# A two-layer encoder trunk: 16 ring slots, tables made on chip, a last sum in two banks

## The diff under test

- The ring has 16 slots. The low parts of a split chunk are written over the chunk itself, `w_lo` is gone, and every slot is loaded again only when its products are done. Chunk 4 is no longer split.
- The identity and the pooling's bands are made on the chip by GpSimd from VectorE's memsets; masks are one column for each 64 keys; the rotation tables hold the cosines once. What is left of the constants comes with x in one transfer. The final gain is loaded as two rows and spread by TensorE.
- Buffers of the mixer share space. The halo rows (the 64 before the 128) are computed in other column groups: keys and values in two halves, the pooling's input in quarters of 32 columns.
- The last sum is made in two PSUM banks of 256 columns, with the residual added by an identity product; ScalarE sums the squares from PSUM while it makes them, and takes the root with the mean folded in. The last chunk comes in two. The result leaves in parts of 320 and 192 columns from two engines.

```diff
-SLOTS = 12
-HI_SLOTS, LO_SLOTS = 3, 2
+SLOTS = 16
+HI_SLOTS = 3
...
-            for t in (HT // 2 - 1, HT - 1):
-                add((l, "down", 0), "w_ffn_down", (t,), both)
+            add((l, "down", 0), "w_ffn_down", (HT // 2 - 1,), both)
+            for c in range(0, BANK, BANK // 2):
+                add((l, "down", 0), "w_ffn_down", (HT - 1,), [(c, BANK // 2), (BANK + c, BANK // 2)])
...
-PLAIN = [0, 1, 2, 3] + [...]
+PLAIN = [0, 1, 2, 3, 4] + [...]
...
-        ring = tile("ring", [P, SLOTS, SLOT])
+        ring_at = end[0]
+        ring = [tile(f"ring{i}", [P, SLOT]) for i in range(SLOTS)]
+        ring_lo = [tile(f"ring_lo{i}", [P, SLOT], F32R, at=ring_at + 4 * SLOT * i) for i in range(SLOTS)]
         w_hi = tile("w_hi", [P, HI_SLOTS, SLOT], F32R)
-        w_lo = tile("w_lo", [P, LO_SLOTS, SLOT], F32R)
...
                 if n >= SLOTS:
-                    if n - SLOTS in SPLIT:
-                        sp.wait_ge(lo_ready, SPLIT.index(n - SLOTS) + 1)
-                    else:
-                        sp.wait_ge(products, n - SLOTS + 1)
+                    sp.wait_ge(products, n - SLOTS + 1)
                 if n == SLOTS + 1:
                     sp.wait_ge(e_done, 1)
...
+                if n == 0:
+                    sp.dma_start(xe[:], x_extra).then_inc(xe_in, 16)
+                if n == 8:
+                    sp.dma_start(poolw[:], pool_w).then_inc(poolw_in, 16)
+                if n == DONE[0, "ffn_both", 5] + SLOTS - 1:
+                    for strip in range(4):
+                        sp.dma_start(bias[32 * strip:32 * strip + 1], gate_bias[strip:strip + 1, 1, :]
+                                     ).then_inc(rows_in, 16)
+                    for h in range(2):
+                        sp.dma_start(fgain[32 * h:32 * h + 1], final_gain[h:h + 1]).then_inc(rows_in, 16)
-            for h in range(2):
-                sp.dma_start(fgain[h * HALF:(h + 1) * HALF], final_gain[h:h + 1].to_broadcast([HALF, BANK])
-                             ).then_inc(fgain_in, 16)
...
-            act.dma_start(con[:, 0:C_FIRST], consts[:, 0:C_FIRST]).then_inc(first_in, 16)
-            act.dma_start(xe[:], x_extra).then_inc(xe_in, 16)
-            act.dma_start(con[:, C_FIRST:], consts[:, C_FIRST:]).then_inc(con_in, 16)
...
@@ ScalarE, the end
-                act.wait_ge(s["x_done"], h + 1)
-                nc.scalar.activation(sq[:, half], xf[:, half], ACT.Square).then_inc(s["squared2"], 1)
+                act.wait_ge(products, LAST + h + 1)
+                nc.scalar.activation(sq[:, half], psum[:, B_SUM[h], 0:BANK // 2], ACT.Square, accum_out=ss[:, h:h + 1]
+                                     ).then_inc(s["squared2"], 1)
+            act.wait_ge(s["folded"], 2)
+            nc.scalar.activation(ms[:], psum[:, B_FOLD, 0:1], ACT.Sqrt, bias=eps[:], scale=1.0 / D_MODEL
+                                 ).then_inc(s["rooted2"], 1)
             act.wait_ge(s["inverse2"], 2)
-            root(rstd[:], inv[:]).then_inc(s["rooted2"], 1)
+            act.wait_ge(weighted, 2)
+            move(mix[:, LEFT:BANK], final[:, LEFT:BANK], rstd[:]).then_inc(s["x_done"], 1)
+            act.wait_ge(s["x_done"], 1)
+            act.dma_start(out[:, LEFT:BANK], mix[:, LEFT:BANK]).then_inc(out_sent, 16)
...
@@ TensorE, the halo rows and the last sum
-                        nc.tensor.matmul(psum[0:HALF, B_E, 0:2 * KV_WIDTH], eT[:, k, :], wkv[:, k, :],
-                                         start=k == 0, stop=k == KT - 1)
                         for h in range(2):
-                            mm = nc.tensor.matmul(psum[EXTRA[h], B_E, 0:POOL_WIDTH // 2], eT[:, k, HALF - QUARTER:HALF],
-                                                  wu[:, k % 4, h * POOL_WIDTH // 2:(h + 1) * POOL_WIDTH // 2],
-                                                  start=k == 0, stop=k == KT - 1)
+                            nc.tensor.matmul(psum[h * HALF:(h + 1) * HALF, B_E, 0:KV_WIDTH], eT[:, k, :],
+                                             wkv[:, k, h * KV_WIDTH:(h + 1) * KV_WIDTH], start=k == 0, stop=k == KT - 1)
+                        for g in range(N_GROUPS):
+                            mm = nc.tensor.matmul(psum[EXTRA[g], B_EXT, 0:P], eT[:, k, HALF - QUARTER:HALF],
+                                                  wu[:, k % 4, g * P:(g + 1) * P], start=k == 0, stop=k == KT - 1)
...
+                    def add_down(k, tile_of, halves=(0, 1)):
+                        for c in halves:
+                            for h in range(2):
+                                mm = nc.tensor.matmul(psum[h * HALF:(h + 1) * HALF, B_SUM[c], 0:BANK // 2], hidden_half(k),
+                                                      tile_of(h, c), start=False, stop=k == HT - 1)
+                        return mm
+                    pe.wait_ge(s["hT_ready"], len(ffn) - 1)
+                    for c, half in enumerate(HALVES):
+                        nc.tensor.matmul(psum[:, B_SUM[c], 0:BANK // 2], ident, xf[:, half], start=True, stop=False)
...
@@ GpSimd, the bands (cut)
+            nc.gpsimd.affine_select(ident[:], ones[:], [[-1, P]], ALU.is_equal, 0.0, base=0, channel_multiplier=1
+                                    ).then_inc(ident_ready, 1)
...
+            for h, part in enumerate((own_rows, rows_before)):
+                band = pool_main[part, :, part]
+                nc.gpsimd.affine_select(band, band, [[0, N_GROUPS], [1, HALF]], ALU.is_ge, 0.0, base=0,
+                                        channel_multiplier=-1).then_inc(band_step, 1)
+                for g in range(N_GROUPS):
...
+                    mm = nc.gpsimd.affine_select(band, band, [[-1, HALF]], ALU.is_ge, 0.0, base=reach,
+                                                 channel_multiplier=1)
...
+            for g in range(N_GROUPS):
+                mm = nc.gpsimd.tensor_tensor(pool_main[:, g, :], pool_main[:, g, :], ident, ALU.subtract)
+            mm.then_inc(band_ready, 1)
...
@@ VectorE, the low parts and the end
-                if j >= LO_SLOTS:
-                    dve.wait_ge(products, SPLIT[j - LO_SLOTS] + 1)
-                nc.vector.tensor_tensor(w_lo[:, j % LO_SLOTS, 0:WIDTHS[n]], ring[:, n % SLOTS, 0:WIDTHS[n]],
+                nc.vector.tensor_tensor(ring_lo[n % SLOTS][:, 0:WIDTHS[n]], ring[n % SLOTS][:, 0:WIDTHS[n]],
                                         w_hi[:, j % HI_SLOTS, 0:WIDTHS[n]].bitcast(F32), ALU.subtract
                                         ).then_inc(lo_ready, 1)
...
-            dve.wait_ge(products, DONE[1, "down", 0])
-            for half in HALVES:
-                nc.vector.tensor_tensor(xf[:, half], psum[:, B_DOWN[0], half], xf[:, half], ALU.add
-                                        ).then_inc(s["x_done"], 1)
+            dve.wait_ge(fgain_ready, 1)
             for h, half in enumerate(HALVES):
                 dve.wait_ge(s["squared2"], h + 2)
-                row_sum(ss[:, h:h + 1], sq[:, half]).then_inc(s["summed2"], 1)
-            dve.wait_ge(s["folded"], 2)
-            mean(ms[:], psum[:, B_FOLD, 0:1]).then_inc(s["mean_sq2"], 1)
-            dve.wait_ge(s["mean_sq2"], 2)
-            nc.vector.reciprocal(inv[:], ms[:]).then_inc(s["inverse2"], 1)
-            dve.wait_ge(fgain_in, 32)
+                nc.vector.tensor_tensor(final[:, half], psum[:, B_SUM[h], 0:BANK // 2], fgain[:, half], ALU.mult
+                                        ).then_inc(weighted, 1)
             dve.wait_ge(s["rooted2"], 2)
-            for half in HALVES:
-                nc.vector.scalar_tensor_tensor(mix[:, half], xf[:, half], rstd[:], fgain[:, half], ALU.mult, ALU.mult
-                                               ).then_inc(s["x_done"], 1)
+            nc.vector.reciprocal(rstd[:], ms[:]).then_inc(s["inverse2"], 1)
+            dve.wait_ge(s["inverse2"], 2)
+            dve.wait_ge(weighted, 2)
+            nc.vector.tensor_scalar(mix[:, 0:LEFT], final[:, 0:LEFT], rstd[:], None, ALU.mult).then_inc(normed, 1)
```

More of the change, by code:

```diff
@@ L30 @@
 QUARTER = CHUNK // 2
-EXTRA = [slice(HALF + h * QUARTER, HALF + (h + 1) * QUARTER) for h in range(2)]
+EXTRA = [slice(g * QUARTER, (g + 1) * QUARTER) for g in range(N_GROUPS)]
 PAIRS = 4
@@ L55 @@
 C_PART = C_SINK + DEPTH * PAIRS
[L56 to L61, removed]
+C_MASK = C_PART + 4
+C_ROPE = C_MASK + 4
+C_COUNT = C_ROPE + 2 * TURN
+C_ALL = C_COUNT + N_GROUPS * REACH
 STRIPS0 = [(i * BANK, min(BANK, D_FF - i * BANK)) for i in range(-(-D_FF // BANK))]
@@ L136, with trunk @@
 DONE = {label: n + 1 for n, (label, _) in enumerate(CHUNKS)}
-PLAIN = [0, 1, 2, 3] + [n for n, (label, _) in enumerate(CHUNKS) if label in ((0, "ffn_gate", 0), (0, "ffn_up", 0))][0:2]
+LAST = len(CHUNKS) - 2
+PLAIN = [0, 1, 2, 3, 4] + [n for n, (label, _) in enumerate(CHUNKS) if label in ((0, "ffn_gate", 0), (0, "ffn_up", 0))][0:2]
 SPLIT = [n for n, (label, _) in enumerate(CHUNKS) if label[0] == 0 and n not in PLAIN]
-def trunk(nc, x_main, x_extra, stream, consts, pool_w, gate_bias, final_gain, out):
```

(93 more changed lines are left out.)

223 lines of the change are left out of this document (115 added, 108 removed).

## The computation

```python
for l in range(2):
    h = rmsnorm(x, norm_mix[l])
    u, q, k, v = split(h @ w_in[l])                      # 512, 512, 128, 128 wide
    a = multiscale_pool(u, pool_w[l], pool_scale[l]) @ w_branch_pool[l]   # causal windows 2, 4, 8, 16
    q, k = rope(q, pos), rope(k, pos)
    b = swa_sink_attention(q, k, v, sinks[l]) @ w_branch_attn[l]
    g_a, g_b = split(sigmoid(h @ w_gate[l] + b_gate[l]))
    x = x + (g_a * a + g_b * b) @ w_out[l]
    h2 = rmsnorm(x, norm_ffn[l])
    x = x + (silu(h2 @ w_ffn_gate[l]) * (h2 @ w_ffn_up[l])) @ w_ffn_down[l]
return rmsnorm(x, norm_final)
```

## Where the time went without the edit

| | |
|---|---|
| time, median of 3 | 365.13 us (363.75 to 376.19) |
| span of the profiled execution, slowest core (core 1) | 363.1 us |
| spans of the 8 cores in it | 358.2 to 363.1 us |
| PE / PEld / DVE / ACT / POOL busy | 325.1 / 189.2 / 160.7 / 142.6 / 34.0 us |
| DMA | 116.07 MB, mean 320 GB/s |
| the chain that ended last | PE 59%, DMA 24%, DVE 10% |
| constants (`con`, second part), from issue to landing | 608 KB, 15.4 us |
| final gain, spread over 128 partitions by two transfers | 128 KB each, 27.3 us |
| SyncE's queue waiting for VectorE's low parts before a chunk | 131.3 us in 43 waits |

### Profiler output for the unedited kernel

One profiled execution on the slowest core, in us unless ns is written; L12 is line 12 of the kernel. 1 busy time (PEld: TensorE's weight loads), 2 busy tenths in 40 slices (PEclk: granted clock), 3 DMA queues, 4 the chain that ended last, 5 costly groups with the idle time before them and its releaser, 6 DMA issues.

```text
span 363.1 us, 3611 instructions; the slowest of 8 cores (358.2 to 363.1 us)
## 1 busy us (share of the span) xinstructions
PE 325.1 (90%) x1443; PEld 189.2 (52%) x1443; DVE 160.7 (44%) x164; ACT 142.6 (39%) x142; POOL 34.0 (9%) x45
## 2 busy tenths in 40 slices
PE   7696999988989899999999999999999978777764
PEld 7263377755764687777987765432233322221111
DVE  1325253994988589888988830131120000000002
ACT  3307465475565577777777341221022010102001
POOL 3422920151000000000000004000000000000000
PEclk9699998999999999999999999999988888888887
DMA  6999999999997999999999999999999999999970
GB/s 181 321 341 342 344 343 335 338 334 344 331 339 231 269 317 338 336 345 341 344 342 349 344 318 324 341 347 340 345 344 344 341 351 309 341 343 337 341 239 32
DMA packets 17240, 116.07 MB, mean 320 GB/s; under 512 B 2036, under 2 KB 2420, under 8 KB 4296
## 3 DMA queue, kind: packets, MB, share of 16 engines
q1 hardware_dynamic: 16576, 114.30, 93.7%
q10 hardware_dynamic: 520, 1.51, 1.5%
q0 software_dynamic: 128, 0.03, 0.1%
HBM read 115.57 MB, written 0.26 MB: 319 GB/s over the span
## 4 chain that ended last, share of the span: by engine, by line
PE 59%; DMA 24%; DVE 10%; issue 2%; ACT 2%; SPq 1%; POOL 1%; DVEq 0%; ACTq 0%
DMA ring<-stream 24%; PE psum L611 17%; PE psum L577 11%; PE psum L578 10%; PE psum L579 10%; DVE w_lo L1089 6%; PE psum L568 3%; PE psum L558 3%; ACT w_hi L332 2%; PE psum L669 1%; PE psum L672 1%; POOL probs L1052 1%; SPq L308 1%; PE psum L716 1%; PE psum L804 1%
## 5 line engine op out<-in xcount | busy, mean ns | idle before, releaser
L1089 DVE TENSOR_TENSOR w_lo<-ring,w_hi 128x2048 fp32r<-128x2048 f32 x48 | 109.8, 2296 | 40.1 <-PE psum L579 30.9
L332 ACT ACTIVATE w_hi<-ring 128x2048 fp32r<-128x2048 f32 x48 | 91.5, 1915 | 37.9 <-PE psum L579 33.2
L611 PE MATMUL psum<-ring,nT 128*64 128x512 f32 (+2 forms) x288 | 68.6, 617 | 7.1 <-DMA ring<-stream 6.9
L577 PE MATMUL psum<-w_hi,n_lo 128*128 128x512 f32 (+1 forms) x124 | 49.1, 396 | 4.9 <-DVE w_lo L1089 3.1
L578 PE MATMUL psum<-w_lo,n_hi 128*128 128x512 f32 (+1 forms) x124 | 47.8, 385 | 0.0
L579 PE MATMUL psum<-w_hi,n_hi 128*128 128x512 f32 (+1 forms) x124 | 47.6, 384 | 0.0
L611 PEld LDWEIGHTS psum<-ring,nT 128*64 128x64 f32 x288 | 21.3, 148 | 47.2 <-issue 45.6
L611 PE MATMUL psum<-ring,hT 128*64 128x512 f32 x88 | 25.4, 710 | 8.4 <-DMA ring<-stream 8.3
L577 PEld LDWEIGHTS psum<-w_hi,n_lo 128*128 128x128 f32 x124 | 23.6, 191 | 13.4 <-issue 5.8
L1261 DVE SCALAR_TENSOR_TENSOR gate<-psum,rstd,gate 128x512 f32<-128x512 f32 (+2 forms) x9 | 6.3, 703 | 53.4 <-PE psum L611 53.4
L600 PE MATMUL psum<-ring,nT 128*128 128x512 f32 (+1 forms) x56 | 23.9, 582 | 3.7 <-DMA ring<-stream 3.7
(11 more groups left out here) (185 smaller groups left out, 329.7 us busy)
## 6 DMA issues: line engine op xcount, KB each, us to landing
ring<-stream SPq DMA_DIRECT2D x101, 1024.0 KB, 15.1
ring<-stream SPq DMA_DIRECT2D x8, 768.0 KB, 28.5
ring<-stream SPq DMA_DIRECT2D x2, 512.0 KB, 32.3
con<-consts ACTq DMA_DIRECT2D x1, 608.0 KB, 15.4
x<-x_main SPq DMA_DIRECT2D x1, 512.0 KB, 6.2
poolw<-pool_w ACTq DMA_DIRECT2D x1, 512.0 KB, 20.0
xe<-x_extra ACTq DMA_DIRECT2D x1, 256.0 KB, 10.6
fgain<-final_gain SPq DMA_DIRECT2D x2, 128.0 KB, 27.3
```

The source lines that it names most:

```text
L332: return nc.scalar.activation(dst, src, ACT.Copy, scale=scale)
L577: nc.tensor.matmul(out, lhs_lo[:, k, :], hi, start=start, stop=False)
L611: mm = nc.tensor.matmul(psum[h * HALF:(h + 1) * HALF, bank, 0:width], lhs(k), w[:, 2 * i + h, :], start=k == k_first, stop=k == k_last)
L1089: nc.vector.tensor_tensor(w_lo[:, j % LO_SLOTS, 0:WIDTHS[n]], ring[:, n % SLOTS, 0:WIDTHS[n]], w_hi[:, j % HI_SLOTS, 0:WIDTHS[n]].bitcast( ...
```

## On the chip

Run time went down by 2.8%.

| | before | after |
|---|---|---|
| time, median of 4, us | 364.44 | 354.52 (353.77 to 355.95) |
| ratio of the times | | 0.972, 95% interval 0.966 to 0.977 |
| span of the slowest core, profiled execution, us | 363.1 | 352.6 |
| spans of the 8 cores, us | 358.2 to 363.1 | 348.9 to 352.6 |
| DMA, MB | 116.07 | 115.28 |

The change is a gain of 2.8%. Ratios in this document leave out executions in which one half of the chip ran at a visibly lower clock; where too few others were left, no ratio is given.

The account below looks back on a forecast made before the run. The prediction took the weight stream at 342 GB/s to bound the kernel. From 365.1 us it subtracted 4.5 (starvation), 2.4 (bytes) and 2.1 (tail), giving 356.1, taken as 356.5 us for small losses, range 353.5 to 361.

Parts of the forecast that it names:

- The stream sets the end: Whole kernel: time is the bytes at 342 GB/s, plus stretches where the stream starves, plus what follows the last landing.
- Starvation: Weight stream from 109 to 136 us, at 230, 270 and 313 GB/s: 5.6 us lost, 4.5 us expected back.
- The count of slots: Ring during layer 0's second norm: 12 + 2 slots before against 16 leaves two chunks more, 6 us of stream.
- Bytes: Constants from about 0.7 to 0.16 MB, spread gain's 0.25 MB nearly gone: 0.8 MB less, 2.4 us.
- The end: Chain after the last landing: fewer small steps and finer last chunks, together 2.1 us shorter.
- The shorter chain of small steps: End of kernel: the 0.44 us addition, 0.43 us row sum and one small mean step leave the chain.
- finer last chunks: End of kernel: smaller last chunks should shorten the 4.46 us of matmuls by about 1 us.
- GpSimd's extra work: Some thirty small band operations before the keys are ready; a stall of one or two us there would be hidden.

## Looking back

### Why the prediction was right, and where its terms were off

**The main cause.** Most of the gain came from a weight stream that no longer starves. Each core reads its weights as one stream of chunks of about 1 MB into a ring of slots. Before, the stream fell to 230 to 313 GB/s from about 109 to 136 us, instead of 342, while TensorE was held up by the second norm and slots came free late. Counted as us of stream at 342 GB/s that did not flow between 63 and 153 us (the stream's loss, mean of the eight cores), 5.9 us were lost before and 0.4 after. The slots do it: with 12 in place of 16, and all else of the change kept, the loss was 9.0 us and the kernel took 361.2 us instead of 354.1. That is 7.1 us, beside 10.6 us between the changed kernel and the one before on that chip. It is not the share of the ring in the gain, as the changed kernel with 12 slots starves more than the kernel before did.

**The stream sets the end: right.** The prediction took the time as bytes at 342 GB/s, plus starved stretches, plus what follows the last landing. With 0.79 MB put back early the changed kernel took 2.7 us more, and its last chunk landed 2.5 us later.

**Starvation, 4.5 of 5.6 us back: right within what the runs resolve.** The stream's loss fell by 5.5 us. By the landings the stretch of the hold, from the 26th to the 41st chunk, took 3.6 us less.

**The count of slots, "12 + 2 against 16": this is the step that was off.** The prediction took the kernel before as one with 14 slots, two of them for low parts, and expected the last two of the 16 to bring the 4.5 us. In the changed kernel the last two are worth 1.65 us by the medians (intervals that overlap) and 2.2 us of stream's loss; with 14 slots it lost only 2.5 us where the kernel before lost 5.9. So 3.4 us of the 5.5 came from something else in the change. The other half of the count held: in the kernel before, the two slots of the low parts given to the ring were worth nothing (ratio 0.999, 0.996 to 1.002), though TensorE also came 3.5 us later to its hold there, after waiting 5.5 us for GpSimd and running at half clock behind it. Which part of the rest made 14 slots better in the changed kernel was not isolated. The smaller halo block (products for the rows before the core's own ran from 33.3 to 39.2 us instead of 35.7 to 44.8) and later first loads are both candidates. With the loads moved to the start, 14 slots lost 3.7 us and 16 lost 1.2, but the two took the same time, 362.15 and 362.14 us.

**Bytes, 2.4 us: right**, measured 2.7.

**The end, 2.1 us: a little too large.** With the old end put back into the changed kernel, 9.8 us followed the last landing for which TensorE waited, and 8.1 us with the new one: 1.65 us. The shorter chain of small steps gave its part, 1.25 us where 1.1 was forecast. Of the 1 us expected from finer last chunks 0.4 came. TensorE no longer waited for the small chunks at all. In the slowest core after the change it waited until 344.5 us for the last chunk of 1 MB, the three small ones landed by 347.0 us while it worked, and 28 of the 32 matmul records behind that wait stand on the chain. The stream ends slowly: the rate of the DMA falls over the last five us, though the chunks keep landing.

```profile
339.00:340.00 1.00, 1.00 (x13) 0.64 (x11) 0.00 (x0) 0.00 (x0) 0.00 (x0) 1.00 1.06 328
340.00:341.00 1.00, 0.60 (x6) 0.14 (x2) 0.00 (x0) 0.00 (x0) 0.00 (x0) 1.00 0.73 219
341.00:342.00 1.00, 0.00 (x0) 0.00 (x0) 0.00 (x0) 0.00 (x0) 0.00 (x0) 1.00 0.51 197
342.00:343.00 1.00, 0.90 (x8) 0.63 (x10) 0.00 (x0) 0.00 (x0) 0.00 (x0) 1.00 0.26 107
343.00:344.00 1.00, 1.00 (x10) 0.43 (x6) 0.00 (x0) 0.00 (x0) 0.00 (x0) 1.00 0.18 70
```

(busy us of PE, PEld, DVE, ACT, POOL; PEclk; DMA share; GB/s). The Trainium skill's page "DMA: Bandwidth & Descriptors", section "Why a DMA increments its semaphore by 16 and not by 1", says that only the full count means that all data have landed; a DMA share that decays from 1.06 to 0.18 fits engines that end one after another, though no row here shows them singly.

**GpSimd's extra work: hidden, as expected.** Its bands were done at 25.6 us and the keys' first rotation began at 30.1 us. TensorE did wait 4.8 to 7.9 us for GpSimd's parts of the bias product, where it had not waited before. But the parts were ready only 0.9 us later (46.3 against 45.4 us, means of the cores), within the one or two us allowed. TensorE stood there 8.1 us sooner, at 40.0 instead of 48.1 us. The kernel before with the ring's change alone, which makes no bands, has such a wait too (5.5 us). With 16 slots the stream kept its rate through it.

The sum: 4.5 + 2.4 + 2.1 = 9.0 us were forecast (356.1 us, given as 356.5). Measured one by one, the terms are 5.5 (or 3.6 by landings) + 2.7 + 1.65 = 9.9 (or 8.0) us, and 10.6 us came. What is left over, 0.7 to 2.6 us, is not assigned. It shows in the landings behind the hold: the 41st chunk landed 6.3 us earlier than before, the last one 8.5. The forecast time was closer than its slot count deserved, since what the last two slots did not bring came from other parts of the change; to that extent it was luck.

### What to carry to other kernels

Where a prefetched stream sets the time, look for the stretches in which its rate drops, and price slots by the longest hold of the consumer and not one by one: slots are worth most until the hold is bridged and less after (here 5.4 us for slots 13 and 14, and 1.65 for 15 and 16, by medians). Memory freed by making constants on the chip can pay twice, once in bytes (2.7 us here) and once as slots. Giving up earlier release of a buffer costs slots: with 12 slots freed only by the products the stream lost 9.0 us, and the kernel before, with 12 freed earlier and two more for low parts, 5.9. Price both by what they lead by in the stretch where the stream starves, and read there who frees the slot. And when an engine waits for another, look which of the two moved: here the waiting one had come 8.1 us sooner.

### What the runs showed of the hardware

- A wait of 5 us costs TensorE more than its length. In the kernel before with the ring's change alone, after the 5.5 us for GpSimd, the granted clock was 0.50 (the 1.2 GHz level) and the next 5 us held 11 matmuls instead of 29. The changed kernel has the same after its own wait of 4.8 us: 0.50 from 47 to 52 us with 11 matmuls, then 0.99 with 32 in the next 5 us (windows of its slowest core, columns as above):

```profile
42.00:47.00 5.00, 0.21 (x2) 0.09 (x1) 2.29 (x1) 1.91 (x1) 4.63 (x6) 0.83 1.02 349
47.00:52.00 5.00, 5.00 (x11) 3.66 (x12) 0.00 (x0) 0.00 (x0) 1.61 (x5) 0.50 0.98 341
52.00:57.00 5.00, 5.00 (x32) 4.31 (x30) 2.23 (x1) 4.15 (x4) 0.00 (x0) 0.99 1.01 339
```

  The Trainium skill's page "TensorE: Matmul & The Clock Gate", section "HAM oscillation — how this bites in real kernels", warns of idle gaps between bursts that send the clock back to half; the traces agree.
- Halo products of 128 columns in more column groups took 5.9 us in place of 9.1 for the same work (33.3 to 39.2 us against 35.7 to 44.8), both at a granted clock of 1.00.
- The time from issue to landing of a 1 MB chunk did not fall below about 5 us, even where the stream starved (shortest between 95 and 140 us: 5.9 us before the change, 5.1 with 12 slots in the changed kernel, 4.8 with the ring's change alone). It tells how full a queue is only above that.
- The same operation of GpSimd on the same shape took 0.72 us in one kernel and 2.78 us in another (one sine product of the query's rotation, 128x256). In the changed kernel one took 2.78 and its twin right behind it 0.74. The cause is open.
